# Reordering the vector engine's steps in the odd layer's projection, and splitting a wait of the delta stage

**Trace summary.** The page is one execution under the profiler, slowest core; times in us unless marked ns, Lnnn a source line. Parts: engine busy times, 40 slices in busy tenths (PEclk is TensorE's granted clock), DMA queues, the critical chain, the costliest instruction groups (busy, mean ns, idle before and its releaser), DMA issues.

```text
span 2263.1 us, 46708 instructions
## 1 busy us (share of the span) xinstructions
PE 2214.6 (98%) x18627; PEld 2162.6 (96%) x18627; DVE 1707.3 (75%) x2960; ACT 1168.1 (52%) x2229; POOL 452.1 (20%) x353
## 2 busy tenths in 40 slices
PE   9999999999999999999999999999989999999998
PEld 8999999988989999999999999999988899999998
DVE  8868887556575959887977888689765657778985
ACT  5546665233323536665545666454444544546664
POOL 2111112000051201110401111244033632111111
PEclk9999999999999999999999999999999999999999
DMA  4478984222202458986248888322310002488991
GB/s 137 125 172 188 200 199 127 91 81 85 91 11 94 107 140 173 209 186 172 78 127 191 193 190 196 106 75 75 94 53 2 30 29 94 113 193 189 194 203 64
DMA packets 372311, 287.19 MB, mean 127 GB/s; under 512 B 9562, under 2 KB 365406, under 8 KB 372089
## 3 DMA queue, kind: packets, MB, share of 16 engines
q1 hardware_dynamic: 267502, 227.79, 33.2%
q0 software_dynamic: 92288, 48.24, 16.7%
q10 hardware_dynamic: 12306, 8.18, 1.3%
HBM read 278.07 MB, written 6.10 MB: 126 GB/s over the span
## 4 chain that ended last, share of the span: by engine, by line
PE 74%; DVE 10%; DMA 8%; issue 3%; ACT 3%; POOL 1%; SPq 0%; ACTq 0%; DVEq 0%; POOLq 0%
PE ps L945 31%; PE ps L692 12%; PE ps L846 9%; PE ps L1013 6%; DMA wsum_added<-ffn_w_out 5%; PE ps L989 4%; DMA wsum_added<-ffn_w_in 3%; PE ps L1047 2%; DVE cacc L2707 2%; DVE wl L677 1%; PE ps L3608 1%; DVE pre L2696 1%; ACT cacc L2776 1%; DVE xl L715 1%; PE ps L1969 1%
## 5 line engine op out<-in xcount | busy, mean ns | idle before, releaser
L945 PE MATMUL ps<-bop,wh 128*128 128x272 f32 x4032 | 760.7, 288 | 0.5 <-ACT comb L1382 0.5
L945 PEld LDWEIGHTS ps<-bop,wh 128*128 128x128 f32 x4032 | 633.2, 188 | 0.8 <-DVE wl L837 0.7
L945 PE MATMUL ps<-bop,wl 128*128 128x272 f32 x2016 | 582.2, 289 | 0.0
L831 ACT ACTIVATE wh<-raw 128x512 fp32r<-128x512 f32 (+1 forms) x456 | 262.6, 591 | 237.9 <-PE ps L945 89.8
L945 PEld LDWEIGHTS ps<-bop,wl 128*128 128x128 f32 x2016 | 378.7, 188 | 0.0
L837 DVE TENSOR_TENSOR wl<-raw,wh 128x512 fp32r<-128x512 f32 (+1 forms) x456 | 292.1, 659 | 58.1 <-ACT wh L831 53.2
L1382 ACT ACTIVATE comb<-ps 128x272 f32<-128x272 f32 x416 | 164.6, 396 | 201.5 <-PE ps L945 159.2
L989 PE MATMUL ps<-hop,wh 128*128 128x272 f32 x1344 | 253.4, 288 | 6.9 <-ACT comb L1382 6.9
L1259 POOL DMA_DIRECT2D wsum_added<-ffn_w_in x64 | 99.6, 1556 | 670.8 <-DMA wsum_added<-ffn_w_in 610.8
L692 PE MATMUL ps<-xh,wh 128*128 128x288 f32 (+1 forms) x1056 | 225.6, 295 | 3.5 <-DVE wl L677 3.1
L989 PEld LDWEIGHTS ps<-hop,wh 128*128 128x128 f32 x1344 | 210.5, 188 | 8.5 <-issue 8.5
(11 more groups left out here) (521 smaller groups left out, 4329.7 us busy)
## 6 DMA issues: line engine op xcount, KB each, us to landing
raw<-ffn_w_in SPq DMA_DIRECT2D x88, 1024.0 KB, 5.7
raw<-ffn_w_out SPq DMA_DIRECT2D x48, 768.0 KB, 5.1
wsum_added<-ffn_w_in SPq DMA_DIRECT2D x128, 256.0 KB, 6.0
wsum_added<-ffn_w_in POOLq DMA_DIRECT2D x64, 512.0 KB, 8.6
raw<-odd_w_in SPq DMA_DIRECT2D x16, 1024.0 KB, 5.6
raw<-even_w_in SPq DMA_DIRECT2D x14, 1024.0 KB, 4.9
wsum_added<-ffn_w_out SPq DMA_DIRECT2D x64, 192.0 KB, 6.7
wsum_added<-ffn_w_out POOLq DMA_DIRECT2D x32, 384.0 KB, 8.7
```

The costliest lines, as they stand in the source:

```text
L831: nc.scalar.activation(entry(op)[0][:, 0:block_nk(u), :], op_source(u, i), ACT.Copy).then_inc(op_hi.sem, 1)
L945: ins = nc.tensor.matmul(ps[:, bank, 0:TH], w[:, k, :], bop[:, r, k, :], start=i in S_OPEN and k == 0 and a == 0, stop=k == KH - 1 and a = ...
```

**Timings so far.**

- time, median of 3 runs: 2264.44 us (2263.26 to 2267.67)
- the profiled execution, its time: 2264.93 us
- the profiled execution, its span: 2263.1 us
- TensorE (PE) busy: 2214.6 us, 98%
- VectorE (DVE) busy: 1707.3 us, 75%
- ScalarE (ACT) busy: 1168.1 us, 52%
- GpSimd (POOL) busy: 452.1 us, 20%
- the chain that ended last, by engine: PE 74%, DVE 10%, DMA 8%, issue 3%, ACT 3%, POOL 1%

**Task.**

```python
def causal_conv(x, hist, w):
    t = x.shape[1]
    xp = jnp.concatenate([hist.astype(x.dtype), x], axis=1)
    y = sum(xp[:, j:j + t] * w[j] for j in range(CONV_W))
    return jax.nn.silu(y), xp[:, t:]
...
def odd_mixer(h, w_in, conv_w, a_log, dt_bias, out_gain, w_out, conv_hist, s0):
    b, t, _ = h.shape
    proj = h @ w_in
    qkv, gate, a, bl = jnp.split(proj, [3 * C_WIDTH, 4 * C_WIDTH, 4 * C_WIDTH + C_HEADS], axis=-1)
    qkv, conv_new = causal_conv(qkv, conv_hist, conv_w)
    q, k, v = jnp.split(qkv, 3, axis=-1)
    q = l2_normalize(q.reshape(b, t, C_HEADS, C_DK)) * (C_DK ** -0.5)
    k = l2_normalize(k.reshape(b, t, C_HEADS, C_DK))
    v = v.reshape(b, t, C_HEADS, C_DV)
    beta = jax.nn.sigmoid(bl.astype(jnp.float32))
    g = -jnp.exp(a_log.astype(jnp.float32)) * jax.nn.softplus(a.astype(jnp.float32) + dt_bias.astype(jnp.float32))
    o, s_new = gated_delta_recurrence(q, k, v, beta, g, s0)
    o = rms_norm(o, out_gain) * jax.nn.silu(gate.reshape(b, t, C_HEADS, C_DV).astype(jnp.float32))
    return o.reshape(b, t, C_WIDTH).astype(h.dtype) @ w_out, s_new, conv_new
```

**Change tried.** In units 1 to 11 the copy of the unit's first tile out of PSUM is put ahead of the low part of the next weights. The steps of the gates in units 1 to 5 now stand between the low part and the first tile's taps, behind that copy; the step of unit 11 (the inverse norms) stands between the copy of the second tile and that tile's taps. In the delta stage of block 0 TensorE waits for the normalised tiles ahead of the banks that need them and no longer ahead of everything; ScalarE ends the projection with a small exponential.

```diff
-        def conv_tile(i):
+        def conv_in(i):
             c, p = i % 2, odd_banks(i)
             tile_ready(i)
...
             nc.vector.tensor_copy(dtail[:, i, 3:6], pre[c][:, PADT - 3:PADT])
+
+        def conv_taps(i):
+            c = i % 2
             for r in range(1, CONV):
...
         for v in range(16):
             if v == 12:
                 unit_norm(0)
+            if 0 < v < 12:
+                conv_in(2 * v)
             split_lo(dve, U_ODD + v + 1, (v + 1) % 2)
...
             if v == 5:
                 gates_dve_decay(dve)
+            if v < 12:
+                if v == 0:
+                    conv_in(0)
+                conv_taps(2 * v)
+                conv_in(2 * v + 1)
             if v == 11:
                 dve.wait_ge(l2_rt.sem, l2_rt.at(1))
                 nc.vector.reciprocal(l2r, l2r).then_inc(l2_inv.sem, 1)
                 dve.wait_ge(l2_inv.sem, l2_inv.at(1))
                 rows_split(dve, l2r, l2_inv)
                 gates_dve_gam(dve)
-            for i in (2 * v, 2 * v + 1):
-                if i < 24:
-                    conv_tile(i)
-                else:
+            if v < 12:
+                conv_taps(2 * v + 1)
+            else:
+                for i in (2 * v, 2 * v + 1):
                     if i > 24:
                         unit_norm(2 * (i - 24))
                     gate_tile(i)
...
         gate_silu(30)
         gate_silu(31)
+        nc.scalar.activation(touch[:, 0:1], eps[:, 0:1], ACT.Exp)
...
             pe.wait_ge(gt.sem, gt.at(8))
+            if dl.b == 0 and g == 1:
+                pe.wait_ge(l2_done.sem, l2_done.at(15))
             pe.wait_ge(dl_s.sem, dl_s.at(dl.before(g)))
...
             ins.then_inc(dl_gam.sem, 1)
+        if dl.b == 0:
+            pe.wait_ge(l2_done.sem, l2_done.at(16))
         for g in GROUPS:
             pe.wait_ge(dl_v.sem, dl_v.at(dl.before(g)))
...
         pe.wait_ge(proj_out.sem, proj_out.at(I_ODD + 32))
-        pe.wait_ge(l2_done.sem, l2_done.at(16))
         pe.wait_ge(dl_tables.sem, dl_tables.at(32))
```

**Forecast.** The prediction took TensorE to bound the kernel. Its terms, -2.5 us for the projection, +3 us for the new stall and -1 us for the delta stage, came to about nothing: 2264 us, range 2259 to 2269 us.

**After the run.** The kernel needs nearly the same time, 0.17% more.

| | before | after |
|---|---|---|
| time, median of 20 runs | 2264.57 us (2263.26 to 2267.67) | 2268.45 us (2266.39 to 2272.8) |
| ratio to before | | 1.0017, 95% interval 1.001 to 1.0023 |
| span of the profiled execution | 2263.1 us | 2267.3 us |
| TensorE busy | 2214.6 us | 2218.2 us |
| VectorE busy | 1707.3 us | 1706.1 us |

The change costs 3.9 us. TensorE is again 98% busy, and the chain that ended last is still TensorE's for 74%.

A forecast was written before the change was run, and what follows sets the result against it.

The forecast's parts named there:

- a gain of 2.5 us: Odd layer's projection, units 1 to 8: copying each first tile before the low part gains 1 to 4 us, say 2.5.
- a new stall of 3 us: Unit 11, tile 24: inverse norms end about 6 us in, TensorE wants them after about 2.9 us, so it stalls some 3.
- a gain of 1 us: Start of the delta stage: split wait and early exponential return about 1 us of 1.25 us idle and a 1.28 us table load.
- the slower way: Low part later without gain, new stall lowering the clock to 0.89: about 2270 us; chance of over 0.2% slower 0.15.
- perhaps: Behind the new stall at tile 24: perhaps a lower clock; no size of its own in the sum.
- the first tap could run on ScalarE beside the low part: Projection: the earlier copy lets ScalarE's first tap overlap the low part; nothing saved where ScalarE's chain is late; within the 2.5 us.
- the copies would leave the time in which GpSimd stretches VectorE's instructions: Projection: copies moved ahead of the low part escape GpSimd's stretching of VectorE's instructions; part of the 2.5 us gain.

**Why the prediction was wrong.**

**The outcome.** The forecast was no difference, 2264 us as the sum of a gain of 2.5 us, a new stall of 3 us and a gain of 1 us. The kernel took 2268.45 us, 3.9 us more than the 2264.57 of before. The time lies inside the range of 2259 to 2269 us, but the ratio of 1.0017 (1.001 to 1.0023) is a slowdown, which the sum had not given. What happened is close to the slower way that the prediction had named and not summed: the low part came later without a gain, and the new stall was followed by a lower clock. It had put that at about 2270 us.

**The main cause of the slowdown: the inverse norms of unit 11.** The prediction saw that they would move behind the copy of the unit's last tile and so end about 6 us after TensorE begins tile 24, while TensorE wants them half way through it, 3 us in, for a product that spreads them over the partitions. That was right: the wait measured 3.2 us. With this one step moved in the kernel before and nothing else, the time rose by 4.7 us to 2269.66 us. With it put back in the changed kernel, the time fell to 2264.61 us, level with before. With the step left late but TensorE's product moved behind the whole of tile 24, it fell to 2265.22 us. The term was somewhat too small: 3 us forecast, while these three comparisons, each set against the kernel before timed beside it, give 4.7, 4.2 and 3.5 us. The interval of the first, 2.5 to 6.6 us, still holds 3. The trace of the run with the step alone splits its 4.7 us into 3.4 us up to the reader and 1.4 us behind it, where the granted clock of a 15 us stretch was 0.89: in slices of 1 us it was 0.50 from 1621 to 1623 us, which is the 1.2 GHz level, and 1.00 again from 1624 us on. The lower clock stood in the text as a "perhaps" and not in the sum.

**The step that failed: a gain of "1 to 4 us over units 1 to 8, say 2.5" from the earlier copy.** The forecast was 4.4 us too low, and 3.7 us of this is this term. The projection's new order alone measured 2266.05 us, 1.2 us more than before. Its interval (0.9995 to 1.0013) includes no difference but not a gain of 2.5 us; the traces put it at 1.0 us more up to the end of unit 9. Two arguments stood behind the gain. What follows on them is read from the traces; no run took GpSimd's or ScalarE's work away.

First, it was argued that the first tap could run on ScalarE beside the low part, so that VectorE would not wait for it. VectorE's idle time ahead of the taps, with its count and the longest in us, was this over the whole projection, before and after:

```profile
DVE cacc L2707 <- ACT cacc L2776: 16.7, 20, 3.7
```

```profile
DVE cacc L2710 <- ACT cacc L2786: 14.6, 15, 3.7
```

Four waits of 0.61 us went away, three of them behind unit 8. The long waits belong to ScalarE's own chain and stayed: 3.71 us at 1523 us before and 3.72 us after, and the one of 1.21 us in unit 6 grew to 2.14 us. The short wait ahead of each second tile, 0.55 us, was not touched by the earlier copy.

Second, it was argued that the copies would leave the time in which GpSimd stretches VectorE's instructions. They did in part, but the low part and the taps took their place. From 1475 to 1589 us the small copies of 128x3 took 10.8 us in place of 15.0, the low parts 24.1 in place of 20.6, and the taps 52.3 (50 of them) in place of 48.5 (49). The kernel before at unit 5, the timeline of VectorE, GpSimd and TensorE:

```profile
1531.29 2.29 DVE L677 TENSOR_TENSOR wl<-raw,wh 128x2048 fp32r<-128x2048 f32 x1
...
1531.43 3.10 POOL L3557 TENSOR_TENSOR l2x<-db 128x544 f32<-128x544 f32 x1 [4.66 <-ACT db L2767]
...
1533.64 0.52 PE L692 MATMUL ps<-xh,wh 128*128 128x288 f32 x2 [0.87 <-DVE wl L677]
```

The changed kernel at the same unit:

```profile
1530.83 0.68 DVE L2696 TENSOR_TENSOR pre<-ps,rstd 128x512 f32<-128x512 f32 x1
1530.97 1.09 POOL L3572 TENSOR_TENSOR l2x<-db 128x544 f32<-128x544 f32 x1 [4.66 <-ACT db L2777]
1531.43 0.65 DVE L2697 COPY pre<-cols 128x3 f32<-128x3 f32 x1
...
1532.33 1.36 POOL L3576 TENSOR_TENSOR l2l<-l2x,l2q 128x544 fp32r<-128x544 f32 x1 [0.27 <-ACT l2q L2782]
1532.36 3.48 DVE L677 TENSOR_TENSOR wl<-raw,wh 128x2048 fp32r<-128x2048 f32 x1
...
1533.65 3.14 POOL L3572 TENSOR_TENSOR l2x<-db 128x544 f32<-128x544 f32 x1
...
1535.89 0.52 PE L692 MATMUL ps<-xh,wh 128*128 128x288 f32 x2 [2.38 <-DVE wl L677]
```

VectorE reaches this point 0.46 us earlier than before (1530.83 against 1531.29). The copy then takes 1.53 us, and the low part takes 3.48 us in place of 2.29, because GpSimd had begun its instruction 0.03 us ahead of it. TensorE starts the next unit 2.25 us later. Before, the low part came first and GpSimd's instruction was the one that was stretched (3.10 us), for which TensorE did not wait. In the changed kernel the low parts of units 2, 5 and 8 took 3.47 or 3.48 us; before, all eleven from unit 1 on took 2.29 us. The slow low part of unit 2 also delays the gates' column behind it, and TensorE waits 0.5 us for that.

**What was right.** The delta stage's part was expected to give about 1 us. Alone it gave 1.7 us (2263.23 us, ratio 0.9991, 0.9982 to 0.9999). In the trace of the changed kernel TensorE's first wait in this stage fell from 1.25 to 0.57 us. From the end of that wait to VectorE's first product with the decay it took 4.59 us in place of 5.20 (1674.47 to 1679.06, before 1670.11 to 1675.31), as the table load of 1.28 us runs beside other work. Together that is 1.3 us.

**The sum as measured.** 4.7 for the late norms, 1.2 for the projection's order and -1.7 for the delta stage make 4.2 us; the whole change measured 3.9 us. Each of the three is known to about 2 us at best, so that the sum fits so well is in part luck. What is still open is how far the lower clock behind the stall enters the timed median. With the stall filled by matmuls the profiled execution kept its clock at 1.00 and was 1.5 us quicker up to the delta stage, but the median was 2268.83 us, no better than the change, and its interval is too wide to tell.

**What to carry to other kernels.**

An engine that runs in program order delays everything behind an instruction that waits. Before a step moves behind a new wait, find when its reader wants it: here a copy that waits for the end of a unit was put ahead of a 5 us step that TensorE reads 3 us after that end. If the order must stay, the reader can be moved in place of the writer: here the one gave 2265.22 us and the other 2264.61 us, level within the noise. And where two engines stretch each other's instructions, the instruction that a third engine waits for should be the one that starts first; here a copy of 1.5 us put ahead of it exchanged who pays. That is read from the traces, and no run tried an order made for it.

**What the runs showed of the hardware.**

VectorE's subtraction of 128x2048 took 2.29 us when GpSimd's instruction began 0.14 us after it, and 3.48 us when GpSimd's had begun 0.03 us ahead; in the first case GpSimd's product of 128x544 took 3.10 us, though the same product took 1.09 us at 1530.97 in the changed kernel. Whichever began second seems to have waited for the other's end: 1532.33 plus 1.36 is 1533.69, and the low part's 2.29 us from there give 1535.98, against a measured end of 1535.84. The Trainium skill says so in "SBUF — State Buffer", section "Who interferes with whom": a VectorE instruction with two inputs in SBUF contends with a GpSimd instruction that reads SBUF, and the order of issue decides who blocks. The traces here agree with both halves.

A lower clock cost nothing that shows where TensorE was not the one that set the pace. From 1530 to 1545 us the changed kernel ran at a granted clock of 0.89 and the kernel with the projection's order alone at 1.00, and both took 130 us (130.06 and 130.33) from the first low part to the end of unit 9. The other three executions with the new order agree: 130.29 and 130.16 us at 0.89, and 130.29 us at 1.00. VectorE's low parts seem to set the pace there, as the run at the full clock waited longer for them (4.5 us against 2.8).
